# Strassen block products in the second MLP product, with the weight sums on the vector engine

### Which function is being tuned?

```python
h2 = rmsnorm(x, g_mlp[l])                                  # 256 x 1024
u = jax.nn.relu(jnp.einsum('bsd,df->bsf', h2, w_ff1[l]))   # 256 x 4096
x = x + jnp.einsum('bsf,fd->bsd', u * u, w_ff2[l])         # 256 x 1024
return rmsnorm(x, g_final)
```

### What does the change do?

The output of the second MLP product is four blocks (two row tiles by two column halves). A 1 MB unit of `w_ff2` holds 256 rows, so it is a 2x2 grid of 128x512 blocks, and the matching `u * u` is a 2x2 grid of 128x128 blocks. Before, a unit was 8 block products. In chunks 1 to 6 it is now 7, after Strassen's scheme in Winograd's form, each added up in a PSUM bank of its own. For that VectorE makes four sums of weight blocks (T1 to T4, T1 in place of a block of the unit) and four of the `u * u` blocks (S1 to S4); the sums that do not replace a block are split into high and rest as well. The square moves to ScalarE. Chunk 0 and chunk 7 keep 8 products. The first MLP product has one PSUM bank where it had two, and its units are interleaved with those of the second. Chunk 0's rows are added to `xs` by `add_rows0`; the seven banks are put together into `xs` by `combine_banks` and `combine_rows`, while TensorE works on chunk 7. The diff, cut to its core (waits, loads and the parts of chunk 0 and 7 left out):

```diff
+U_BANK = 4
+A11, A21, A12, A22, S3, S1, S2, S4 = range(8)
+B11, T1, B21, B22, T3, T2, T4 = range(7)
+P1, P2, P3, P4, P5, P6, P7 = 5, 2, 1, 6, 0, 3, 7
+PRODUCTS = ((P1, A11, B11), (P4, A22, T4), (P7, S3, T3), (P5, S1, T1), (P2, A12, B21), (P6, S2, T2), (P3, S4, B22))
+FAST = FF_CHUNKS - 1
+
...
+            def high_w1(c, p):
+
+                s, w = ff_landed(c, p), SLOT_W // 2
+                act.wait_ge(u_done, c * 2 + p - 1)
+                for h in range(2):
+                    copy(whi[:, s, h * w:(h + 1) * w], raw[:, s, h * w:(h + 1) * w]).then_inc(w1_hi, 1)
+
+            def high_w2(c, p):
+
+                s, w = ff_landed(c, 2 + p), SLOT_W // 2
+                act.wait_ge(w2_used, c * 2 + p - 1)
+                copy(whi[:, s, w:], raw[:, s, w:]).then_inc(w2_hi, 1)
+                act.wait_ge(t_part, c * 6 + 3 * p - 4)
+                copy(whi[:, s, 0:w], raw[:, s, 0:w]).then_inc(w2_hi, 1)
+                act.wait_ge(t_part, c * 6 + 3 * p - 5)
+                copy(t3_hi[p], t3_raw[:, p, :]).then_inc(w2_hi, 1)
+                act.wait_ge(t24_ready, c * 2 + p - 1)
+                copy(t24_hi[p], t24_raw[:, :, :].rearrange("p a b -> p (a b)")).then_inc(w2_hi, 1)
...
+            def relu_square(c, p):
+
+                act.wait_ge(u_done, c * 2 + p + 1)
+                nc.scalar.activation(prob[:, p, :], ps[:, U_BANK, :], ACT.Relu).then_inc(u_act, 1)
+                act.wait_ge(u_act, c * 2 + p + 1)
+                nc.scalar.activation(prob[:, 2 + p, :], prob[:, p, :], ACT.Square).then_inc(u_sq, 1)
+
+            def lefts_high(c, p):
                 act.wait_ge(u_sq, c * 2 + p + 1)
-                copy(lat_hi[:, 2 * p:2 * p + 2, :].rearrange("p a b -> p (a b)"), prob[:, 2 + p, :])\
-                    .then_inc(uT_hi_done, 1)
-
...
+            def mlp_chunk(c, w2_next=high_w2):
+                relu_square(c, 0)
+                lefts_high(c, 0)
+                high_w1(c + 1, 0)
+                high_w2(c, 1)
+                relu_square(c, 1)
+                high_w1(c + 1, 1)
+                lefts_high(c, 1)
+                w2_next(c + 1, 0)
...
+            def low_w1(c, p):
+                s, w = (U_FF + p) % SLOTS, SLOT_W // 2
+                for h in range(2):
+                    dve.wait_ge(w1_hi, c * 4 + 2 * p + h - 3)
+                    nc.vector.tensor_tensor(wlo[:, s, h * w:(h + 1) * w], raw[:, s, h * w:(h + 1) * w],
+                                            whi[:, s, h * w:(h + 1) * w].bitcast(F32),
+                                            ALU.subtract).then_inc(w1_lo, 1)
+
+            def block_sums(c, p, first=False):
+
+                s = (U_FF + 2 + p) % SLOTS
+                b12, b21, b22 = (raw[:, s, b * HALF:(b + 1) * HALF] for b in (T1, B21, B22))
+                t2, t4 = t24_raw[:, 0, :], t24_raw[:, 1, :]
+                t3 = t3_raw[:, p, :]
+                b11 = raw[:, s, 0:HALF]
+                dve.wait_ge(raw_landed[s], c * 16 + 16 * ((U_FF + 2 + p) // SLOTS + 1))
+                nc.vector.tensor_tensor(t3, b12, b22, ALU.add).then_inc(t_part, 1)
+                dve.wait_ge(t_part, c * 6 + 3 * p - 5)
+                nc.vector.tensor_tensor(b12, b12, b11, ALU.add).then_inc(t_part, 1)
+                dve.wait_ge(t_part, c * 6 + 3 * p - 4)
+                if not first:
+                    dve.wait_ge(w2_hi, c * 8 + 4 * p - 8)
+                nc.vector.tensor_tensor(t2, b12, b22, ALU.add).then_inc(t_part, 1)
+                dve.wait_ge(t_part, c * 6 + 3 * p - 3)
+                nc.vector.tensor_tensor(t4, t2, b21, ALU.add).then_inc(t24_ready, 1)
+
+            def low_w2(c, p):
+                s, w = (U_FF + 2 + p) % SLOTS, SLOT_W // 2
+                n = c * 8 + 4 * p - 8
+                dve.wait_ge(w2_hi, n + 1)
+                nc.vector.tensor_tensor(wlo[:, s, w:], raw[:, s, w:], whi[:, s, w:].bitcast(F32),
+                                        ALU.subtract).then_inc(w2_lo, 1)
+                dve.wait_ge(w2_hi, n + 2)
+                nc.vector.tensor_tensor(wlo[:, s, 0:w], raw[:, s, 0:w], whi[:, s, 0:w].bitcast(F32),
+                                        ALU.subtract).then_inc(w2_lo, 1)
+                dve.wait_ge(w2_hi, n + 3)
+                nc.vector.tensor_tensor(t3_lo[p], t3_raw[:, p, :], t3_hi[p].bitcast(F32),
+                                        ALU.subtract).then_inc(w2_lo, 1)
+                dve.wait_ge(w2_hi, n + 4)
+                nc.vector.tensor_tensor(t24_lo[p], t24_raw[:, :, :].rearrange("p a b -> p (a b)"),
+                                        t24_hi[p].bitcast(F32), ALU.subtract).then_inc(w2_lo, 1)
...
+            def left_sums(c, p):
+
+                u = prob[:, 2 + p, :].rearrange("p (b s) -> p b s", b=4)
+                r = rows[:, p, :].rearrange("p (b s) -> p b s", b=4)
+                n = c * 6 + 3 * p - 6
+                dve.wait_ge(u_sq, c * 2 + p + 1)
+                nc.vector.tensor_tensor(r[:, 0:2, :], u[:, A11:A22 + 1:A22 - A11, :], bcast(u[:, A21, :], 2),
+                                        ALU.subtract).then_inc(s_part, 1)
+                dve.wait_ge(s_part, n + 1)
+                nc.vector.tensor_tensor(r[:, S2 - 4, :], r[:, S1 - 4, :], u[:, A11, :], ALU.add).then_inc(s_part, 1)
+                dve.wait_ge(s_part, n + 2)
+                nc.vector.tensor_tensor(r[:, S4 - 4, :], r[:, S2 - 4, :], u[:, A12, :],
+                                        ALU.subtract).then_inc(s_part, 1)
+
+            def lefts_low(c, p):
+                n = c * 4 + 2 * p - 4
+                dve.wait_ge(left_hi, n + 1)
+                nc.vector.tensor_tensor(left_lo_of[p][:, 0:HALF], prob[:, 2 + p, :],
+                                        left_hi_of[p][:, 0:HALF].bitcast(F32), ALU.subtract).then_inc(left_lo, 1)
+                dve.wait_ge(left_hi, n + 2)
+                nc.vector.tensor_tensor(left_lo_of[p][:, HALF:], rows[:, p, :],
+                                        left_hi_of[p][:, HALF:].bitcast(F32), ALU.subtract).then_inc(left_lo, 1)
...
+            def add_rows0(t):
+
+                if t == 0:
+                    dve.wait_ge(rows0_done, 1)
+                else:
+                    dve.wait_ge(w2_used, 2)
+                for n in range(2):
+                    xr = xs[:, t, n * HALF:(n + 1) * HALF]
+                    nc.vector.tensor_tensor(xr, ps[:, ROW_BANK[2 * t + n], :], xr, ALU.add).then_inc(rows0_read, 1)
+
+            def combine_banks():
+
+                c11, c12, c21, c22 = (xs[:, t, n * HALF:(n + 1) * HALF] for t in range(TT) for n in range(2))
+                dve.wait_ge(w2_used, 2 * FAST)
+                dve.wait_ge(rows0_read, 4)
+                nc.vector.tensor_tensor(c11, ps[:, P2, :], c11, ALU.add).then_inc(bank_read, 1)
+                dve.wait_ge(p1_read, 1)
+                nc.vector.tensor_tensor(v_sum, ps[:, P6, :], p1_copy, ALU.subtract).then_inc(bank_read, 1)
+                dve.wait_ge(bank_read, 2)
+                nc.vector.scalar_tensor_tensor(out=q_sum, in0=ps[:, P5, :], scalar=-1.0, in1=v_sum, op0=ALU.mult,
+                                               op1=ALU.add).then_inc(bank_read, 1)
+                nc.vector.scalar_tensor_tensor(out=c12, in0=ps[:, P3, :], scalar=-1.0, in1=c12, op0=ALU.mult,
+                                               op1=ALU.add).then_inc(bank_read, 1)
+                nc.vector.tensor_tensor(c21, ps[:, P4, :], c21, ALU.add).then_inc(bank_read, 1)
+                dve.wait_ge(bank_read, 5)
+                nc.vector.tensor_tensor(c21, ps[:, P7, :], c21, ALU.add).then_inc(bank_read, 1)
+                nc.vector.scalar_tensor_tensor(out=c22, in0=ps[:, P7, :], scalar=-1.0, in1=c22, op0=ALU.mult,
+                                               op1=ALU.add).then_inc(bank_read, 1)
+
+            def combine_rows():
+                c11, c12, c21, c22 = (xs[:, t, n * HALF:(n + 1) * HALF] for t in range(TT) for n in range(2))
+                dve.wait_ge(bank_read, 7)
+                nc.vector.tensor_tensor(c11, c11, p1_copy, ALU.add).then_inc(comb_part, 1)
+                nc.vector.tensor_tensor(c12, c12, q_sum, ALU.add).then_inc(comb_part, 1)
+                nc.vector.tensor_tensor(c21, c21, v_sum, ALU.subtract).then_inc(comb_part, 1)
+                nc.vector.tensor_tensor(c22, c22, q_sum, ALU.add).then_inc(comb_part, 1)
+                dve.wait_ge(comb_part, 4)
...
-            for t in range(TT):
-                square(0, t)
-                low(U_FF + 3 + t, 0)
+                left_sums(c, 0)
+                lefts_low(c, 0)
+                low_w1(c + 1, 0)
+                block_sums(c, 1)
+                low_w2(c, 1)
+                low_w1(c + 1, 1)
+                left_sums(c, 1)
+                lefts_low(c, 1)
+                if last:
+                    low_last(0)
...
+            low_w1(1, 0)
+            u_rows_low(1)
+            low_w1(1, 1)
+            block_sums(1, 0, first=True)
+            low_w2(1, 0)
+            add_rows0(0)
+            add_rows0(1)
```

(254 more changed lines are left out.)

4 lines of the change are left out of this document (removed).

### Where does the old version spend its time?

How to read it: one execution, slowest core, us unless ns; L and a number is a source line. 1 busy time by engine, 2 the same in 40 slices (tenths; PEclk the granted TensorE clock), 3 DMA queues, 4 the chain that set the end, 5 groups by cost and what they waited for, 6 DMA issues and landing times.

```text
span 382.8 us, 5623 instructions
## 1 busy us (share of the span) xinstructions
PE 371.0 (97%) x2206; PEld 322.4 (84%) x2206; DVE 228.6 (60%) x291; ACT 195.3 (51%) x327; POOL 17.6 (5%) x39
## 2 busy tenths in 40 slices
PE   6999999999999999999999999999999999999992
PEld 6998889876777778888899898989989899898982
DVE  0975973946747646577577665364556536445325
ACT  3995426976655655054464645344534534453213
POOL 4222000000000100000020000000000000000002
PEclk9999999999999999999999999999999999999998
DMA  7998657674333363319164776646565664730002
GB/s 239 329 393 267 250 176 238 214 252 166 110 111 101 118 222 111 110 47 330 64 218 156 239 268 197 217 134 219 165 195 188 184 222 142 219 110 2 0 2 110
DMA packets 38722, 67.29 MB, mean 176 GB/s; under 512 B 2305, under 2 KB 21505, under 8 KB 38449
## 3 DMA queue, kind: packets, MB, share of 16 engines
q1 hardware_dynamic: 36800, 63.44, 49.7%
q0 software_dynamic: 720, 3.35, 2.3%
q10 hardware_dynamic: 1184, 0.27, 0.3%
HBM read 66.00 MB, written 1.05 MB: 175 GB/s over the span
## 4 chain that ended last, share of the span: by engine, by line
PE 92%; ACT 2%; DVE 2%; DMA 2%; issue 1%; POOL 0%; SPq 0%; ACTq 0%; DVEq 0%; POOLq 0%
PE ps L1003 28%; PE ps L1005 28%; PE ps L1004 28%; PE ps L1010 4%; PE ps L1124 2%; PE ps L1150 2%; DMA xs<-in_x_dram 2%; ACT prob L535 1%; DVE negmax L797 1%; PE ps L1115 1%; ACT xT_hi L398 0%; ACT prob L398 0%; DVE xT_lo L750 0%; DVE wlo L686 0%; POOL var L349 0%
## 5 line engine op out<-in xcount | busy, mean ns | idle before, releaser
L398 ACT ACTIVATE whi<-raw 128x1024 fp32r<-128x1024 f32 (+3 forms) x124 | 120.8, 1012 | 53.7 <-PE ps L1005 52.7
L686 DVE TENSOR_TENSOR wlo<-raw,whi 128x1024 fp32r<-128x1024 f32 (+3 forms) x74 | 80.8, 1127 | 21.0 <-ACT whi L398 21.0
L925 DVE TENSOR_TENSOR wlo<-raw,whi 128x1024 fp32r<-128x1024 f32 x50 | 60.0, 1223 | 34.0 <-ACT whi L398 34.0
L1003 PE MATMUL ps<-whi,xT_hi 128*128 128x512 f32 (+3 forms) x208 | 79.0, 380 | 0.7 <-DVE wlo L686 0.4
L1005 PE MATMUL ps<-whi,xT_lo 128*128 128x512 f32 (+3 forms) x208 | 75.6, 363 | 0.0
L1004 PE MATMUL ps<-wlo,xT_hi 128*128 128x512 f32 (+3 forms) x208 | 75.3, 362 | 0.0
L1003 PE MATMUL ps<-whi,lat_hi 128*128 128x512 f32 (+1 forms) x180 | 70.0, 389 | 0.0
L1004 PE MATMUL ps<-wlo,lat_hi 128*128 128x512 f32 (+1 forms) x180 | 69.5, 386 | 0.0
L1005 PE MATMUL ps<-whi,lat_lo 128*128 128x512 f32 (+1 forms) x180 | 69.5, 386 | 0.0
L1005 PE MATMUL ps<-xT_hi,wlo 128*128 128x256 f32 x224 | 63.4, 283 | 0.0
L1004 PE MATMUL ps<-xT_lo,whi 128*128 128x256 f32 x224 | 63.4, 283 | 0.0
(11 more groups left out here) (96 smaller groups left out, 282.7 us busy)
## 6 DMA issues: line engine op xcount, KB each, us to landing
raw<-in_w_ff_dram SPq DMA_DIRECT2D x32, 1024.0 KB, 5.3
raw<-in_w_in_dram SPq DMA_DIRECT2D x14, 1024.0 KB, 5.7
raw<-in_w_out_dram SPq DMA_DIRECT2D x4, 1024.0 KB, 5.0
gates<-in_b_gate_dram POOLq DMA_DIRECT2D x2, 1024.0 KB, 6.8
raw<-in_w_o_a_dram SPq DMA_DIRECT2D x2, 1024.0 KB, 5.1
raw<-in_w_o_b_dram SPq DMA_DIRECT2D x2, 1024.0 KB, 5.0
raw<-in_w_in_dram SPq DMA_DIRECT2D x2, 576.0 KB, 10.8
raw<-in_w_q_up_dram SPq DMA_DIRECT2D x2, 576.0 KB, 5.0
```

Source lines behind the costliest of these rows:

```text
L398: return nc.scalar.activation(dst, src, ACT.Copy, scale=scale)
L686: nc.vector.tensor_tensor(wlo[:, s, h * w:(h + 1) * w], raw[:, s, h * w:(h + 1) * w], whi[:, s, h * w:(h + 1) * w].bitcast(F32), ALU.subtr ...
L925: nc.vector.tensor_tensor(wlo[:, s, h * w:(h + 1) * w], raw[:, s, h * w:(h + 1) * w], whi[:, s, h * w:(h + 1) * w].bitcast(F32), ALU.subtr ...
L1003: nc.tensor.matmul(dst, a_hi, b_hi, start=start, stop=False)
```

### What were the times without the change?

| | |
|---|---|
| median of the timed runs | 384.35 us |
| the profiled execution, its time / its span | 385.01 us / 382.8 us |
| busy over the span: TensorE / VectorE / ScalarE | 371.0 / 228.6 / 195.3 us |
| chain that ended last | TensorE 92%, VectorE 2%, ScalarE 2%, DMA 2% |
| 279 to 300 us, inside the MLP: busy of TensorE / VectorE / ScalarE | 21.00 / 10.61 / 9.18 us of 21.00 |
| granted TensorE clock, 279 to 300 us | 1.00 |

### What was expected?

VectorE was taken to become the MLP's limit at about 23.8 us a chunk, with five longer periods and the ends roughly cancelling. The sum was 384.35 + 6.65 = 391.0 us, range 384.5 to 397.0.

### Faster or slower?

Run time went up by 2.5%.

| | before | after |
|---|---|---|
| median | 384.44 us (384.02 to 384.9, 4 runs) | 394.17 us (393.91 to 394.56, 4 runs) |
| span of the profiled execution | 382.8 us | 392.0 us |
| busy TensorE / VectorE / ScalarE | 371.0 / 228.6 / 195.3 us | 366.8 / 298.8 / 229.8 us |
| matmuls | 2206 | 2170 |

The ratio is 1.0247, 95% interval 1.0233 to 1.0262: 9.7 us slower, with 36 matmuls fewer. The profile's chain of work that ended last (engines' shares) shows that the limit has moved: before, TensorE had 92% of it.

A forecast was written before the change was run, and what follows sets the result against it.

The forecast's parts named there:

- The removed products: MLP, chunks 1 to 6: two 512-column products fewer per chunk, 1.36 us each chunk, 8.2 us in all if TensorE stayed limit.
- VectorE's chunk: MLP loop: steps 21.4 us, dependent operations 1.6 us, ScalarE hand-overs 0.8 us, about 23.8 us, 1.4 us above TensorE's earlier chunk.
- Five periods: From chunk 1 to chunk 6, five chunk periods lengthen to VectorE's pace, adding 7 us.
- Lead and lag at the two ends: At the two ends of chunks 1 to 6, lead and lag were claimed to roughly cancel.
- Combining the banks: After the Strassen chunks, putting the banks together was claimed to hide behind chunk 7's first product.
- The way to the other side: Rival: VectorE's waits hidden, its chunk stays 21.5 us, most removed products count, about 380 us; chance of faster 0.12.

### Why was the prediction right?

**The main cause.** The change makes VectorE the limit of the MLP. Its stream for one chunk takes 23.5 us, where TensorE's had taken 22.4 us before and needs 21.2 us now. With the four sums of weight blocks left out, and every copy, rest and product kept, the kernel took 379.93 us and TensorE ran through the loop without a wait; with the sums it takes 394.17 us. With one of the four sums left out it took 385.9 us, 8.3 us less for 8.6 us of VectorE's time. Of the 9.7 us that the change costs, 5.1 are five longer periods and 3.5 a late start of VectorE's stream; some 1 us is open.

**Forecast 391.0 us (384.5 to 397.0), slower at 0.83; measured 394.17 us.** Direction and mechanism held, and the time lies in the range. The forecast is 3.2 us low, and part of that closeness is luck: with the periods put right it would have been some 1.5 us lower still, so two misses partly cancel.

- *The removed products are worth 8.2 us only if TensorE stays the limit, and it does not.* Right. TensorE now waits some 2 us in 24; putting an eighth product back into every unit, 36 matmuls, cost 0.45 us (394.62 us), since it went into those waits.
- *VectorE's chunk: 21.4 us of steps, plus 1.6 us for operations that wait for the one before, plus 0.8 us for hand-overs, together 23.8 us.* Right, and term by term: 23.53 us in the timeline. The 1.6 us held a guess, since the trace before shows the lost overlap of 0.08 us but not what the semaphore adds. In the trace after, such a wait costs about 0.12 us, more ahead of the third weight sum; with ten of them in a chunk they take some 1.5 us. The three visible hand-overs from ScalarE take 0.18, 0.35 and 0.18 us, together 0.7 us. The plain steps are the rest, 21.3 us.
- *Five periods, 1.4 us longer each, 7 us.* A little high: the mean period is 23.44 against 22.42 us, 5.1 us over five. (The sum adds 6.65 us where five times 1.4 is 7.0.)
- *Lead and lag at the two ends roughly cancel.* This term was mis-sized: it was put at about zero and measured about 4.1 us by the spans (392.0 - 382.8 = 9.2 us, less the 5.1 us of the five periods) and 4.6 us by the medians. Most of it is one wait that the sum did not follow up: the change puts 48 matmuls of chunk 1 (5.7 us) ahead of chunk 0's products for row tile 1, these free the weight slot 5.7 us later, ScalarE's copy and VectorE's rest of the next unit wait for the slot, and VectorE, the engine that is about to become the limit, stands idle for 5.71 us. With only that order turned round the kernel took 390.64 us, 3.5 us less.
- *Combining the banks hides behind chunk 7's first product.* Right: the last Strassen product starts its last matmul at 368.09 us, TensorE goes on to chunk 7 without a gap (a step of 0.23 us), and its last matmul starts at 384.75 us.
- *The way to the other side, VectorE near 21.5 us a chunk and about 380 us.* It did not occur, but its price was about right, if a little low: with all four sums left out the period was 21.21 us, TensorE's own, and the kernel took 379.93 us; with one left out the period was 21.94 us and the kernel took 385.9 us. A period of 21.5 us would lie between these.

What was not tried: the remaining 0.6 to 1.1 us at the ends, and which of TensorE's two waits in a chunk would stay if the first product had two banks.

### What carries over to other kernels?

Less work for the engine that sets the pace is worth nothing beyond the point at which another engine sets it: add up the other engine's new stream per period, step by step from start to start, and compare it with the *shortened* period; here 23.5 against 21.2 us. Once the limit moves, also follow the new limit's stream through the stretch ahead of the loop: a delay there costs nothing while that engine has slack, and is added to the end in full once it has none. Here, turning round the order of two groups of matmuls ahead of the loop started VectorE's stream 3.3 us earlier and made the kernel 3.5 us shorter. And putting the removed work back is a quick test of which engine is the limit: if it costs next to nothing (0.45 us here for 36 matmuls that would take 8.2 us by themselves), the saving never arrived.

### What did the runs show of the hardware?

A VectorE subtraction or sum of 512 float32 elements takes 0.69 us, but its step (start to start) in the changed kernel is 0.60 us when the next instruction waits for nothing recent (286.37 to 286.97 us) and 0.72 to 0.73 us when the next one waits for it to be done (from 281.22 and from 282.76 us). From 281.94 us it is 0.82 us; there the kernel has two waits ahead of the next operation, and this step is mostly 0.82 to 0.93 us in the loop. The Trainium skill, page "VectorE: DVE Perf Modes", section "The DRAIN you can't avoid", says of a row of copies that a semaphore after each one costs nothing extra. The trace agrees for raising a semaphore, which the operations with the 0.60 us step do too; it differs where the next operation waits for it, with about 0.12 us for each such wait, and the measurement decides. The same page, section "The TRN2 errata — SBUF-src ops pay a fixed extra latency per instruction", gives 691 ns for a float32 `tensor_tensor` of 512 elements; the trace agrees (685 to 693 ns by group).

TensorE's clock fell once inside the MLP, after the longest gap, which lies ahead of the loop. Windows of the changed kernel (the column after GpSimd's is the granted clock):

```profile
236.00:238.00 2.00, 0.87 (x4) 0.38 (x2) 1.97 (x3) 2.00 (x3) 0.00 (x0) 1.00 0.97 323
238.00:240.00 2.00, 1.19 (x5) 1.22 (x6) 2.00 (x4) 1.97 (x4) 0.00 (x0) 0.70 0.42 143
240.00:242.00 2.00, 2.00 (x12) 2.00 (x11) 2.00 (x2) 1.75 (x3) 0.00 (x0) 0.50 0.05 8
242.00:244.00 2.00, 2.00 (x18) 2.00 (x18) 1.97 (x4) 0.00 (x0) 0.00 (x0) 0.95 0.80 229
```

TensorE had started its last matmul at 236.48 us and the next at 238.81 us, 2.33 us later; then the granted clock was 0.50, the 1.2 GHz level, and the step of a 256-column matmul went from 0.12 to 0.21 us until about 242 us. A gap of 1.86 us between starts (223.96 to 225.82 us) and those of 1.1 to 1.4 us in the loop left the clock at 1.00. It cost next to nothing here: the products that followed at 246.15 us could not have begun much earlier, because VectorE's rest for them was written only at about 245.7 us, which leaves at most 0.4 us.
